# The last 40 weight loads are issued by the landing of the loads shortly ahead of them

## The edit

```diff
+LANDED_3, LANDED_2 = 40, 12
...
             def load(n):
                 if n >= RAW:
                     used(sp, UNITS[n - RAW])
+                if n >= len(UNITS) - LANDED_3:
+                    early = n - (2 if n >= len(UNITS) - LANDED_2 else 3)
+                    sp.wait_ge(unit_landed[early % RAW], 16 * (early // RAW + 1))
                 sp.dma_start(raw[n % RAW][:], weights[n, :, 0:SLOT]).then_inc(unit_landed[n % RAW], 16)
```

## The program it belongs to

```python
def odd_mixer(h, w_in, conv_w, conv_b, ln_g, ln_b, w_out):
    a, b, g = jnp.split(h @ w_in, 3, axis=-1)          # w_in (2048, 12288)
    u = a * jax.nn.sigmoid(b)
    u = dwconv(u, conv_w) + conv_b
    u = jax.nn.silu(layernorm(u, ln_g, ln_b))
    return (u * jax.nn.silu(g)) @ w_out                # w_out (4096, 2048)
...
        y_p = layernorm(ALPHA * y_p + gt_c * o_p, ln_g[l], ln_b[l])
        y_s = layernorm(ALPHA * y_s + gt_s * o_s, ln_g[l], ln_b[l])
```

## The kernel as it stood

| | |
|---|---|
| median of 3 runs | 1243.86 us (1242.94 to 1257.41) |
| profiled execution | 1243.94 us; span of the slowest core (7) 1242.1 us |
| spans of the 8 cores | 1235.7 to 1242.1 us |
| HBM read | 409.23 MB in each core, 330 GB/s over the span |
| busy share TensorE / VectorE / ScalarE | 83% / 38% / 8% |
| chain that ended last | DMA raw<-weights 69%, PE 28%, DVE 1% |
| weights: issue to landing, median over all 384 | 30.7 us |

### Its profile

How to read it: one execution, slowest core, us unless ns; L and a number is a source line. 1 busy time by engine, 2 the same in 40 slices (tenths; PEclk the granted TensorE clock), 3 DMA queues, 4 the chain that set the end, 5 groups by cost and what they waited for, 6 DMA issues and landing times.

```text
span 1242.1 us, 14978 instructions; the slowest of 8 cores (1235.7 to 1242.1 us)
## 1 busy us (share of the span) xinstructions
PE 1026.5 (83%) x6568; PEld 411.8 (33%) x6568; DVE 474.8 (38%) x755; ACT 102.2 (8%) x238; POOL 31.3 (3%) x60
## 2 busy tenths in 40 slices
PE   0487798899999899898998998879889888687665
PEld 0355454648532233232332222222222222232121
DVE  5666656454520322243231100040839375411002
ACT  0000010000000101010111000020000101024001
POOL 0000000000000000000000000020100101000000
PEclk9989899988887999999998999989999989999998
DMA  9999999999999999999999999999999999999992
GB/s 286 338 328 347 331 340 338 339 345 344 338 334 342 332 344 324 329 347 330 347 335 331 342 343 335 344 340 338 337 343 339 337 342 339 337 346 341 337 345 96
DMA packets 58950, 411.50 MB, mean 331 GB/s; under 512 B 6580, under 2 KB 7348, under 8 KB 9732
## 3 DMA queue, kind: packets, MB, share of 16 engines
q1 hardware_dynamic: 56160, 403.40, 95.2%
q10 hardware_dynamic: 2724, 7.13, 2.1%
HBM read 409.23 MB, written 1.28 MB: 330 GB/s over the span
## 4 chain that ended last, share of the span: by engine, by line
DMA 69%; PE 28%; DVE 1%; SPq 0%; ACT 0%; issue 0%; ACTq 0%
DMA raw<-weights 69%; PE bank L373 16%; PE bank L466 6%; PE bank L463 4%; PE bank L422 1%; PE bank L391 1%; PE bank L435 0%; DVE acc L813 0%; SPq L338 0%; DVE acc_odd L813 0%; ACT z L778 0%; PE bank L493 0%; PE bank L551 0%; PE bank L515 0%; DVE sq L958 0%
## 5 line engine op out<-in xcount | busy, mean ns | idle before, releaser
L373 PE MATMUL bank<-raw,h 128*32 128x512 f32 (+1 forms) x3840 | 463.9, 630 | 57.5 <-DMA raw<-weights 53.0
L373 PEld LDWEIGHTS bank<-raw,h 128*32 128x32 f32 (+1 forms) x3840 | 115.7, 112 | 348.3 <-issue 248.9
L813 DVE SCALAR_TENSOR_TENSOR acc<-raw,cond,acc 128x512 f32<-128x512 f32 x168 | 125.5, 747 | 211.4 <-DMA raw<-weights 211.2
L466 PE MATMUL bank<-raw,h 128*128 128x512 f32 x256 | 132.3, 676 | 20.0 <-DMA raw<-weights 20.0
L463 PE MATMUL bank<-h,raw 128*128 128x256 f32 x512 | 126.3, 409 | 23.4 <-DMA raw<-weights 23.4
L813 DVE SCALAR_TENSOR_TENSOR acc_odd<-raw,cond,acc_odd 128x512 f32<-128x512 f32 x168 | 125.6, 747 | 0.0
L463 PEld LDWEIGHTS bank<-h,raw 128*128 128x128 f32 x512 | 103.8, 206 | 45.4 <-DMA raw<-weights 29.2
L373 PE MATMUL bank<-raw,o 128*32 128x512 f32 (+1 forms) x768 | 87.9, 596 | 9.2 <-DMA raw<-weights 8.9
L422 PE MATMUL bank<-raw,uc 128*64 128x512 f32 x256 | 62.0, 604 | 29.8 <-DMA raw<-weights 29.0
L466 PEld LDWEIGHTS bank<-raw,h 128*128 128x128 f32 x256 | 53.8, 215 | 87.5 <-issue 64.1
L998 DVE TENSOR_TENSOR products<-u,cw 128x1612 f32<-128x1612 f32 x32 | 58.5, 1829 | 58.9 <-POOL u L1060 58.9
(11 more groups left out here) (95 smaller groups left out, 387.5 us busy)
## 6 DMA issues: line engine op xcount, KB each, us to landing
raw<-weights SPq DMA_DIRECT2D x384, 1024.0 KB, 30.7
x<-xT ACTq DMA_DIRECT2D x4, 512.0 KB, 11.1
bias<-bias ACTq DMA_DIRECT2D x4, 384.0 KB, 14.0
kcT<-kcache ACTq DMA_DIRECT2D x4, 256.0 KB, 11.1
cv<-vcache ACTq DMA_DIRECT2D x4, 256.0 KB, 18.3
cw<-conf_w ACTq DMA_DIRECT2D x1, 496.0 KB, 10.5
new_v<-v ACTq DMA_DIRECT2D x4, 104.0 KB
new_k<-k_own ACTq DMA_DIRECT2D x1, 416.0 KB, 10.9
```

What stands on the lines that cost most here:

```text
L373: mm = pe.matmul(bank[a][T32 * c:T32 * c + hi - lo, 0:CHUNK], tokens[:, lo:hi], w[:, c, :], start=k == 0, stop=k == last)
L466: mm = pe.matmul(out[:, 0:CHUNK], h[:, kk, e * P:(e + 1) * P], w[:, t, :], start=kk == 0, stop=kk == KD - 1)
L813: dve.scalar_tensor_tensor(to[:], w[:, t, :], cond[:, kk:kk + 1], to[:], ALU.mult, ALU.add)\
```

## Measured

About level: a run takes 0.27% more time than it did.

| | before | after |
|---|---|---|
| median of 18 runs each | 1243.57 us | 1245.54 us |
| ratio after / before | | 1.0027, 95% interval 1.0016 to 1.0038 |
| span of the profiled execution | 1242.1 us (core 7) | 1246.0 us (core 4) |

The ratio says slower by 0.27%, about 3.4 us; the medians as they stand differ by 2.0 us. The ratio leaves out the runs before in which one half of the cores had a lower clock and ran longer, but keeps one such run after (1260.17 us, cores 0 to 3 at a clock of 0.86, the others at 0.95), and without it the means are 1.0017 apart. So the kernel became slower by 0.15 to 0.3%, about 2 to 3.4 us: small, but clear of 1.

What follows compares the result with a forecast made beforehand. The prediction took the weight stream, up to its last landing, to bound the end. A tail ceiling of 7.7 us, less 1.5 residual and 3.8 lost, left 2.4 us off 1243.9: about 1241 us, range 1235 to 1250 us.

Steps and rivals of the forecast that it cites:

- all three terms of the sum: Tail won, 7.7 less 1.5 us; 0.05 us lost on each of 28 units; 0.2 us on each of 12.
- What bounds the end: Last stretch: TensorE already waits for each landed unit, eight matmuls of 1.94 us follow, so the last landing counts.
- The tail goes away: Thin load from 1214 us: spread evenly, last landing near 1218.5 instead of 1226.2 us, at most 7.7 us; residual 1.5 us.
- Idle fast engines leave bandwidth to the late one: Last units, lead bounded: the late engine alone needs only 2.5 us per unit; 0.05 us lost on each of 28.
- Two in flight "hardly" cover the restart: Last 12 units: two loads hardly cover the path from landing through SyncE's issue to first bytes; 0.2 us lost on each.
- strongest way to the slower side: Restart uncovered with two or three in flight: 0.3 us on 28 units, 0.8 us on 12, 18 us lost; 1256 us.

## Looking back

### Why the prediction was wrong

The forecast was 1241 us, a gain of about 2.5 us; the kernel became slower by 0.27% as the ratio has it, about 3.4 us on 1243.57 us (2.0 us by the medians). The time of 1245.54 us lay inside the range of 1235 to 1250 us and within 2%; the direction was wrong, and all three terms of the sum were too favourable.

**The main cause.** With two 1 MB loads in flight for the last 12 units the stream is paced by the time from an issue to its landing, 6.6 us. The last 12 units advanced 3.38 us each, against 3.03 us before. With three in flight there and nothing else changed, the ratio to the kernel before fell from 1.0027 to 0.9995, 4.0 us. The two were not timed side by side, but two kernels that were show the same: with the depth lowered gradually to three, two or three in flight on the last 12 units gave 1.0018 or 0.9987, 3.9 us apart. With two in flight for all of the last 40 units the ratio rose to 1.0103, 13.5 us above that with three for all of them. These give 0.32 to 0.34 us for each unit at two in flight.

**What bounds the end: right.** The prediction let the last whole landing set the end, as TensorE only waits for data. From that landing to the end of the core it took 15.9 to 16.0 us on all eight cores before, and 15.9 to 16.2 us on seven of eight after.

**The tail goes away: right in mechanism, too large by 1.7 us.** Before, the first of the last unit's sixteen partial landings came 10.0 us ahead of the last one, on the mean over the cores; after, 1.6 us. The prediction read a ceiling of 7.7 us from core 7, whose tail was the longest of the eight, and kept 6.2 us of it. Over all cores the last partial landing came 5.5 us behind the mean one before and 1.0 us after: 4.5 us won.

**"Idle fast engines leave bandwidth to the late one": the step that failed first.** By it, bounding the lead of the fast engines costs next to nothing while three loads are in flight. It was given 0.05 us on each of 28 units, 1.4 us. At the sudden fall from eleven to three in flight, the engines that were ahead ran dry at once and the few late ones could not take up their bandwidth: core 4 moved 299, 182 and 107 GB/s in three stretches of 4 us, against 320 GB/s over the same 12 us before. From unit 343 to 371 the mean landing advanced 89.6 us against 86.2, so 3.4 us went there, and every core lost some (88.1 to 91.5 us against 85.9 to 86.3). Part of what the tail wasted was only moved 130 us earlier. With the same sudden fall and three in flight to the end, four cores whose engines had drifted less (a lag of 2.6 to 3.8 us at unit 343) took only 86.3 to 87.0 us, and four with 4.3 to 5.9 us took 88.4 to 89.8 us. A gradual fall, one unit of depth every 8 units, brought the advance there down from 87.9 us to 86.7 and 87.5, and was worth 0.08 to 0.09%, about 1 us, within the intervals. How much of the measured time the gap cost was not tested by a run; the 3.4 us are the account of the traces.

**Two in flight "hardly" cover the restart: right, and mis-sized.** The restart is the path from a landing through SyncE's next issue to the first bytes. The prediction gave 0.2 us for each of 12 units, 2.4 us; the rate was 0.33 us, 4.0 us. In each round the number of packets being moved fell from 15.4 at the issue to 12.8 two microseconds later; with three in flight it stayed at 15.8 or more. SyncE's issue, 1.30 us in the prediction, took 0.33 us of it. The prediction's strongest way to the slower side named this mechanism, but with 0.8 us per unit, and a loss on units with three in flight too; those carried 340 GB/s at a share of 0.99.

**The sum.** The terms as measured are -4.5 for the tail, +3.4 for the step and +4.1 for the last 12 units: +3.0 us. The terms of the forecast were -6.2 and +3.8. A wrong sign came from three errors of 1.7 to 2 us, all to the same side. The sum is that of one execution of each kernel, and it is nearer to the 3.4 us of the ratio than to the 2.0 us of the medians.

**What stays open.** With the gradual fall and three in flight to the end the kernel gained only 0.13% (ratio 0.9987, 0.9975 to 1.0000). In the traces of the experiments the engines were closer together to begin with: the lag of the last partial landing at unit 343 was 4.0 and 3.8 us on the mean in the two kernels that had changed nothing by then, and 2.9 and 3.0 us on their slowest cores, against 6.6 and 5.8 us on the mean in the first two traces. So less could be won there; no trace of the kernel before was taken beside them. Why some engines fall behind at all was not found: the records don't say which engine moved a packet.

Two in flight may also act on the end of the program. In the profiled executions of the three kernels with two in flight at the end, the slowest core took 18.2, 17.9 and 17.3 us from the last landing to its end, with TensorE's clock falling to its lower level already during the last matmuls on weights; in those with three it took 15.9 us. One execution each doesn't tell how often that happens.

### What to carry to other kernels

Multiply the depth in flight by the transfer time of one load at full flow, and compare it with the time from issue to landing at that depth. With three loads of 1 MB that was 9.2 us against 9.0 to 9.3 us, and the DMA share stayed at 0.99 to 1.00. With two it was 6.1 us against 6.6 us; the share fell to 0.91 to 0.95, at 0.33 us for each load. A thin tail of a stream, with one DMA engine busy of sixteen, shows how far the engines have drifted apart, but its area on the slowest core is a ceiling and not a gain. Here evening the engines out cost 3.4 us earlier of the 4.5 us won at the end, so charge it in full until a trace shows otherwise. Where a change sums a gain and two costs of a few us each, read each over all cores before the sign is called.

### What the runs showed of the hardware

- The partial landings of a unit drift apart slowly, from 3.4 us over the first 24 units to about 10 us at the last one, while the mean DMA share stays at 0.98 to 1.00 up to 1210 us (core 7 before). A share of 1.00 doesn't mean that the engines are at the same place in the queue.
- A late engine alone moved 25 GB/s, and the unit landings in that tail came 2.5 us apart, against 343 GB/s / 16 = 21 GB/s each in full flow. So a late engine with nobody beside it gained about 0.6 us on each unit in these rows. The Trainium skill, "HBM Reference", section "Specifications (TRN2)", says that a core streaming alone is bounded by its 16 DMA engines at about 425 GB/s, and that two cores of a pair get about 358 GB/s each; the trace is near both, with 343 GB/s at full flow while all cores stream, and 25 GB/s for one engine alone, which times 16 would be 400, an estimate.
- SyncE's issue of a load is short. With at most three in flight, every one took 0.33 us; the view has the loads of core 4 after 1190 us:

```profile
L344 SPq DMA_DIRECT2D raw<-weights x10: 327/327/328, 1191.1 to 1220.5; - x10
```

  The median of 1.30 us at the end of the kernel before, with ten ahead, was therefore not the cost of the issue itself; the prediction had taken it for that. For units 120 to 335 of the same kernel, with 8 to 9 ahead on the mean, the median was 0.33 us too.
- TensorE's granted clock fell near the end on some cores. On core 4 after, the last eight matmuls took 3.00 us instead of 1.96, and the clock then stood at its lower level of 1.2 GHz (0.50):

```profile
1225.00:1230.00 5.00, 2.95 (x12) 0.58 (x8) 0.00 (x0) 0.00 (x0) 0.00 (x0) 0.86 0.11 43
1230.00:1235.00 5.00, 3.44 (x12) 2.28 (x10) 0.75 (x2) 0.60 (x1) 0.00 (x0) 0.50 0.00 0
```

  Ahead of it TensorE had waited 2.05 us for the last unit. On core 7 it had waited 1.96 us there and its last eight matmuls still took 1.94 us, so the length of that wait doesn't tell the two apart. In the execution of core 4, from the last landing to the end of the core took 1246.0 - 1227.8 = 18.2 us, against 1242.1 - 1226.2 = 15.9 us on core 7 before: 2.3 us of this one span. The other seven cores after took 15.9 to 16.2 us, so this is no constant part of the change's cost.
